# Order of the sixth gate's sigmoid and the convolution's square root on ScalarE

**Profile.** How to read it: one execution, slowest core, us unless ns; L and a number is a source line. 1 busy time by engine, 2 the same in 40 slices (tenths; PEclk the granted TensorE clock), 3 DMA queues, 4 the chain that set the end, 5 groups by cost and what they waited for, 6 DMA issues and landing times.

```text
span 1043.9 us, 14345 instructions
## 1 busy us (share of the span) xinstructions
PE 1026.3 (98%) x5058; PEld 867.5 (83%) x5058; DVE 833.8 (80%) x1165; ACT 653.1 (63%) x896; POOL 27.9 (3%) x75
## 2 busy tenths in 40 slices
PE   7999999999999999999999998999999999999998
PEld 6888888878888897888888877888888988898887
DVE  5799887765554546689888668999899999999997
ACT  6658655554343445567655556777777687767774
POOL 6000000040000000000000000000000000000000
PEclk9999999999999999999999999999999999999999
DMA  9735545675655554634455475899999989999993
GB/s 270 239 108 182 171 157 196 205 239 196 202 173 192 193 175 140 197 116 161 145 187 173 162 282 182 299 373 327 332 340 354 344 317 356 342 343 316 373 336 136
DMA packets 115396, 248.74 MB, mean 238 GB/s; under 512 B 4960, under 2 KB 29602, under 8 KB 115344
## 3 DMA queue, kind: packets, MB, share of 16 engines
q1 hardware_dynamic: 113344, 243.55, 67.6%
q0 software_dynamic: 2000, 4.51, 1.8%
HBM read 246.99 MB, written 1.05 MB: 238 GB/s over the span
## 4 chain that ended last, share of the span: by engine, by line
PE 87%; DVE 7%; ACT 2%; DMA 2%; issue 1%; SPq 0%; DVEq 0%; ACTq 0%
PE bank L369 26%; PE bank L371 26%; PE bank L370 26%; DVE wlo L357 2%; DMA ring<-in_w_in 2%; PE bank L1010 1%; ACT whi L350 1%; DVE dacc L1629 1%; DVE h L1423 1%; PE bank L923 1%; DVE x L1421 1%; PE bank L920 1%; PE bank L945 1%; PE bank L944 1%; DMA ring<-in_moe_w_gate 1%
## 5 line engine op out<-in xcount | busy, mean ns | idle before, releaser
L357 DVE TENSOR_TENSOR wlo<-ring,whi 128x1024 fp32r<-128x1024 f32 (+2 forms) x506 | 540.3, 1121 | 94.0 <-ACT whi L350 92.1
L350 ACT CAST whi<-ring 128x1024 fp32r<-128x1024 f32 (+2 forms) x506 | 462.9, 974 | 86.2 <-PE bank L371 74.9
L369 PE MATMUL bank<-whi,hTh 128*128 128x512 f32 (+3 forms) x992 | 376.0, 379 | 2.9 <-DVE hTl L1398 1.3
L371 PE MATMUL bank<-whi,hTl 128*128 128x512 f32 (+3 forms) x992 | 370.7, 374 | 0.0
L370 PE MATMUL bank<-wlo,hTh 128*128 128x512 f32 (+3 forms) x992 | 370.6, 374 | 0.0
L369 PEld LDWEIGHTS bank<-whi,hTh 128*128 128x128 f32 x992 | 186.8, 188 | 34.1 <-issue 2.3
L371 PEld LDWEIGHTS bank<-whi,hTl 128*128 128x128 f32 x992 | 186.6, 188 | 29.2
L370 PEld LDWEIGHTS bank<-wlo,hTh 128*128 128x128 f32 x992 | 186.8, 188 | 28.4 <-issue 0.5
L369 PE MATMUL bank<-whi,oTh 128*128 128x512 f32 x392 | 155.0, 395 | 0.0
L371 PE MATMUL bank<-whi,oTl 128*128 128x512 f32 x392 | 153.0, 390 | 0.0
L370 PE MATMUL bank<-wlo,oTh 128*128 128x512 f32 x392 | 152.8, 390 | 0.0
(11 more groups left out here) (306 smaller groups left out, 736.0 us busy)
## 6 DMA issues: line engine op xcount, KB each, us to landing
ring<-in_w_in SPq DMA_DIRECT2D x40, 1024.0 KB, 5.1
ring<-in_moe_w_down SPq DMA_DIRECT2D x40, 1024.0 KB, 6.1
ring<-in_moe_w_gate SPq DMA_DIRECT2D x32, 1024.0 KB, 7.9
ring<-in_moe_w_up SPq DMA_DIRECT2D x32, 1024.0 KB, 8.6
ring<-in_moe_w_gate SPq DMA_DIRECT2D x16, 768.0 KB, 8.0
ring<-in_moe_w_up SPq DMA_DIRECT2D x16, 768.0 KB, 4.4
ring<-in_ffn_w_gate SPq DMA_DIRECT2D x11, 1024.0 KB, 5.0
ring<-in_ffn_w_up SPq DMA_DIRECT2D x11, 1024.0 KB, 5.2
```

The costliest lines, as they stand in the source:

```text
L350: nc.scalar.copy(whi[pc.part(hf)][:, 0:n], pc.raw[:, hf * n:(hf + 1) * n]).then_inc(hi_done, 1)
L357: nc.vector.tensor_tensor(wlo[q][:, 0:n], pc.raw[:, hf * n:(hf + 1) * n], whi[q][:, 0:n].bitcast(F32), ALU.subtract).then_inc(lo_done, 1)
L369: nc.tensor.matmul(o, sh, wh, start=start, stop=False)
L371: return nc.tensor.matmul(o, sl, wh, start=False, stop=stop)
```

**Old kernel.**

- median of 3 runs: 1043.95 us (1043.32 to 1045.08)
- the profiled execution: 1045.65 us, span 1043.9 us
- busy: TensorE, VectorE, ScalarE: 1026.3, 833.8, 653.1 us
- chain that ended last: PE 87%, DVE 7%, ACT 2%, DMA 2%
- granted TensorE clock: 0.997

**Task.**

```python
proj = h @ w_in
gates, pa, pb, pc, pd = jnp.split(proj, IN_SPLITS, axis=-1)
...
o_d = conformer_conv(da, dg, d_conv_w, d_conv_b, d_ln_g, d_ln_b)   # layernorm of a conv, then silu
y = sum(jax.nn.sigmoid(gates[..., n * D_MODEL:(n + 1) * D_MODEL]) * (o @ w_branch[n])
        for n, o in enumerate((o_a, o_b, o_c, o_d)))
return y @ w_out
```

**Patch.** At s = 26 ScalarE's program has the sixth gate (j = 5) ahead of the square root of the convolution's variance; before, it stood behind it. Nothing else is moved, and nothing is added or removed in the source.

```diff
                     if s == 26:
+                        gate_ev(5)
                         act_e.wait_ge(dvar_mm, l + 1)
                         nc.scalar.activation(dsd, bank[7][:, 0:T], ACT.Sqrt, bias=eps[:, 0:1]).then_inc(dms_root, 1)
                     if s == 27:
...
-                    if GATE0 < s < W0 and (s - GATE0) % 3 == 1 and s > GATE0 + 1:
+                    if GATE0 < s < W0 and (s - GATE0) % 3 == 1 and s > GATE0 + 1 and s != 26:
                         gate_ev((s - GATE0) // 3)
```

**Effect.** New time over old: 1.0020, so close to no change.

The changed kernel takes 1046.57 us (median of 22 runs, 1044.66 to 1047.95) where the kernel before takes 1044.01 us (22 runs, 1042.81 to 1045.50). The ratio is 1.0020, with a 95% interval of 1.0014 to 1.0027: slower by about 2.1 us, between 1.5 and 2.8. The medians are 2.56 us apart, but runs of one kernel spread over 2.7 us and more (14 runs of the changed kernel at a granted clock of 0.997 or 0.998 took 1046.38 us or more, its 8 runs at 0.999 or 1.000 at most 1045.93), so this text goes by the ratios with their intervals and not by differences of medians. The profiled execution has a span of 1045.3 us (1043.9 before) at a granted clock of 0.998.

The account below looks back on a forecast made before the run. The prediction took TensorE to set the pace: a removed stop against a longer new wait, 0.95 us net loss per layer, 1.9 us for two layers, so 1043.95 + 1.9 = 1045.9 us, range 1043.9 to 1047.2.

Parts of the forecast that it names:

- The stop that goes: TensorE's once-per-layer wait for the sixth gate's sigmoid, behind square root and table load; removal forecast to save about 0.5 us per layer.
- The root that comes later: ScalarE's square root, its table load no longer hidden, forecast to end near 167.2 us instead of 165.54, 1.7 us later.
- The new wait: TensorE before the seventh branch, forecast to wait about 1.4 us for branch D's lower part; 0.95 us net loss per layer.
- The way to the other side: VectorE and ScalarE reorder so branch D's lower part is ready by 178.6; only removed stops count, about 1042.9 us.

**Why the prediction was right.**

The prediction was 1045.9 us, 1.9 us over the kernel before. Measured were 1046.57 us against 1044.01, a ratio of 1.0020 (1.0014 to 1.0027), which is 2.1 us. The prediction's own ratio, 1045.9 / 1043.95 = 1.0019, lies in that interval. It gave 0.53 to no change within 0.2% and 0.43 to a loss beyond that; the measured ratio lies on that bound, so on which side of it the time falls is left to chance.

**The main cause.** With the gate's sigmoid first, the square root's table load of 1.28 us no longer hides in a wait (before, it started at 158.91 us and the root at 165.07 us) but lies between the gate and the root. The root ends 1.7 us later, VectorE's chain behind it ends 1.4 us later, and TensorE, which before never waited for the lower part of branch D, stands idle for it for 1.27 us in each layer, ahead of the branch projection of step 6 (the seventh branch). With that lower part moved ahead of a split on VectorE and all else as changed, TensorE did not stop and the kernel took 1042.28 us, a ratio of 0.9987 (0.9978 to 0.9996) to the kernel before. The same move without the change gave 1.0002. The new stop costs 1.56 us of TensorE's time per layer and the stop that went gives back 0.67 us: 0.89 us net, 1.8 us in two layers.

**The stop that goes.** The prediction said that the sigmoid would end well before TensorE wants it and that about 0.5 us per layer would be saved. It ended 2.2 us before TensorE used it (165.13 against 167.29), and the stop went. Its price was too low: TensorE's stretch from the start of the variance matmuls to the first gate column of step 7 took 17.90 us before and 17.23 us with the lower part of branch D also moved ahead of a split, where neither stop was left, so the stop was worth 0.67 us. The prediction counted the 0.37 us of idle time and the slower first matmul, 0.11 us. But the idle time in the row counts from the modelled end of a matmul that lasts 0.39 us, and matmuls in a row start 0.23 us apart, so some 0.16 us more is lost than the row shows.

**The root that comes later.** The prediction put the end of the root 1.7 us later and the end of the lower part 1.7 - 0.26 = 1.44 us later, since VectorE has no other slack. The trace has 1.73 us and 1.37 us: VectorE's rows overlap by 0.08 us where it does not wait (a row starts at 170.12 us, the one ahead of it ends at 170.20), so its slack was a little more than the 0.26 us shown.

**The new wait.** A wait of about 1.4 us and a net loss of 0.95 us per layer were forecast, the loss from the two starts of the seventh branch and 0.1 us for restarting and not from the price of the stop, so the low price did no harm. The trace shows 1.27 us of idle time, and the same stretch grew by 0.89 us in each layer. Nothing between the layers absorbed the shift: from the variance matmuls of the first layer to those of the second it is 396.36 us after (163.66 to 560.02) and 395.44 before (164.01 to 559.45), 0.92 us more. The sum of 1.8 us for both layers is within the measured interval.

**The way to the other side.** If the lower part were ready in time, about 1042.9 us was forecast. That case did not come by itself, but the run with the lower part moved ahead of a split made it true: 1042.28 us, by its ratio of 0.9987 a gain of 1.4 us (0.4 to 2.3) where the forecast had 1.05 us. Two stops at the measured 0.67 us are 1.3 us.

**The load or the gate.** With a plain copy in place of the root (branch D is then not normalised), no load is needed, and the two orders took the same time: 1042.81 us with the gate first, 1042.69 us with it behind. The gate in front delayed the copy by 0.3 us, which TensorE just absorbed: it stopped at no matmul, and a weight load waited 0.16 us. So of the root's 1.7 us the gate's work accounts for 0.3 us and the table switch for 1.4 us; the load is what makes the order matter. How much of the 0.3 us would show with a root in place of the copy, which is 0.1 us shorter, no run tells.

**What to carry to other kernels.**

Here a table load cost nothing where the engine would have waited anyway, and 1.4 us of delay where the order put it between work that was ready and work that another engine needed. So before moving an activation, note which table is active on either side and which load comes out of hiding. When a stop is taken from the engine that sets the pace, follow what has been pushed back to its next consumer, along the queues in between, and compare its new time with the moment that consumer becomes ready. Here moving the pushed-back result ahead of a 2.35 us split that TensorE did not need yet turned a loss of 2.1 us into a gain of 1.4 us.

**What the runs showed of the hardware.**

From the end of the gate at 165.13 us to the start of the root at 166.44 us, the switch of tables took 1.31 us, and its load 1.28 us of that. The Trainium skill, in "ScalarE: Activation LUTs", section "What ACT_TABLE_LOAD costs", states about 1283 ns for the load and about 1380 ns of drain, 2.66 us for a switch. The trace agrees on the load; no drain of that length shows in front of or behind it here.

In these traces a load ran ahead of the wait of the activation that needs it. Before, the root's load started at 158.91 us, and the root, which waited for the variance, at 165.07 us. After, the load for branch D's sigmoid ran from 168.81 to 170.09 us, and the sigmoid's input, the result of VectorE's scaling, was ready only at 170.20 us (169.46 + 0.74), so the load delayed that sigmoid by nothing that the trace shows.

A stop of TensorE cost more here than its idle time in the rows: 0.37 us shown cost 0.67 us of the stretch from the variance matmuls to step 7 (17.90 - 17.23), and 1.27 us shown cost 1.56 us (18.79 - 17.23), about 0.3 us more each time.
